# Preparation of a transformer layer: low parts of the weights shared out anew, key tasks between the value tiles, rows turned stream by stream, last additions on VectorE

## The edit

Low pieces are dealt by kind: GpSimd makes pieces 0 and 1 of cq, all four of kd in layer 0 and pieces 0 and 1 of kd in layer 1, and VectorE the others. High pieces come two at a time. The ukv halves now stand ahead of the uq halves, and a vd tile follows every second ukv half. The ada8 chunk of either layer is summed in the merge (in layer 1 it was there before). The chunks have other slots, and ada5 is loaded early into the slot that lies on the value buffer. `hidden_t` and `hidden` go by streams (latent, then context), four banks a stream with two column blocks in each, and begin when a stream's first tile is normed. The last additions are all VectorE's. Hunks left out below are the same change in ScalarE's `hidden`, the calls of `low_event`, and removed definitions.

```diff
@@ -153,18 +153,16 @@
 def layer_chunks(l):
+    prep = [(l, name, s) for name, s in (
+        ("ckv", 0), ("cq", 1), ("ada4", 2), ("kd", 3), ("ada5", 5), ("qd", 0), ("ada6", 2), ("vd", 1), ("ada7", 3), ("ukv", 0),
+        ("uq", 2), ("om", 0), ("od", 1), ("g0", 3), ("g2", 2), ("ada8", 5), ("ada9", 4), ("ada10", 5), ("ada11", 4))]
+    end = [(l, name, s) for name, s in (
+        ("out0", 5), ("out1", 3), ("back", None), ("shd", 4), ("shg", 0), ("shu", 1))]
+    gates = [(l, "g1", 3), (l, "g3", 2)]
     if l == 0:
-        order = [(0, f"ada{n}", n) for n in range(4)]
-        order += [(0, name, s) for name, s in (
-            ("ckv", 0), ("cq", 1), ("ada4", 2), ("kd", 3), ("ada5", 0), ("qd", 2), ("ada6", 1), ("vd", 0), ("ada7", 3), ("uq", 1),
-            ("ada8", 2), ("ukv", 0), ("om", 3), ("od", 2), ("g0", 1), ("g2", 0), ("ada9", 4), ("ada10", 5), ("ada11", 4))]
-        order += [(1, "ada0", 5), (0, "g1", 1), (0, "g3", 0), (1, "ada1", 4), (1, "ada2", 5), (1, "ada3", 4)]
-        order += [(0, "out0", 5), (0, "shd", 4), (0, "back", None), (0, "shg", 1), (0, "out1", 3), (0, "shu", 0)]
-        return order
-    return [(l, name, s) for name, s in (
-        ("ckv", 0), ("cq", 1), ("ada4", 2), ("kd", 3), ("ada5", 0), ("qd", 2), ("ada6", 1), ("vd", 0), ("ada7", 3), ("uq", 1),
-        ("ukv", 2), ("om", 3), ("od", 0), ("g0", 1), ("g2", 2), ("ada8", 4), ("ada9", 5), ("ada10", 4), ("g1", 1), ("g3", 2),
-        ("ada11", 5), ("out0", 5), ("shd", 4), ("back", None), ("shg", 1), ("out1", 3), ("shu", 0))]
+        return ([(0, f"ada{n}", n) for n in range(4)] + prep + [(1, "ada0", 5)] + gates +
+                [(1, "ada1", 4), (1, "ada2", 5), (1, "ada3", 4)] + end)
+    return prep + gates + end
 def mod_streams(l, n):
@@ -174,10 +172,10 @@
-ADA_PREP = [[(0, n) for n in range(4, 9)], [(1, n) for n in range(4, 8)]]
-ADA_MERGE = [[(0, n) for n in range(9, 12)] + [(1, n) for n in range(4)], [(1, n) for n in range(8, 12)]]
-PREP_STEPS = [[2] * 4 + [5] * 4 + [4] * 8 + [5] * 4, [2] * 4 + [4] * 2 + [2] * 4 + [4] * 2 + [0] * 4]
-MERGE_STEPS = [[8] * 14 + [0] * 2, [3] * 10 + [2] + [0] * 5]
+ADA_PREP = [[(l, n) for n in range(4, 8)] for l in range(DEPTH)]
+ADA_MERGE = [[(0, n) for n in range(8, 12)] + [(1, n) for n in range(4)], [(1, n) for n in range(8, 12)]]
+PREP_STEPS = [[1] * 4 + [5] * 4 + [2] * 8 + [6] * 4, [1] * 4 + [2] * 2 + [2] * 4 + [0] * 2 + [4] * 4]
+MERGE_STEPS = [[8] * 16, [3] * 10 + [2] + [0] * 5]
 FIRST_PE = 3 * P
@@ -194,18 +192,22 @@
 SPLIT = ("cq", "kd", "qd", "vd")
-DVE_LOWS = (0, 1)
-def split_pieces(l, i):
+def low_event(l, kind, p):
+    return "pool_wl" if p < {"cq": 2, "kd": 4 if l == 0 else 2}.get(kind, 0) else "dve_wl"
+def split_pieces(l, i, engine):
     nq = TILES if l < DEPTH - 1 else LTILES
     counts = (TILES, nq, TILES, nq)
     for kind, n in zip(SPLIT, counts):
         if i < n:
-            per = 4 // n
-            return [(kind, p) for p in range(per * i, per * (i + 1))]
+            when = {"act": (0, 0, 1, 1), "dve": (0, 1, 2, 3), "pool": (0, 0, 1, 2) if kind == "kd" else (0, 1, 2, 3)}[engine]
+            return [(kind, p) for p in range(4) if when[p] * n // 4 == i and (engine == "act" or low_event(l, kind, p) == engine + "_wl")]
         i -= n
     return []
@@ -217,9 +219,17 @@
     tasks += [("cq", t, 0) for t in range(nq)]
     tasks += [("kd", t, 0) for t in range(TILES)]
     tasks += [("qd", t, 0) for t in range(nq)]
-    late = [("uq", t, h) for t in range(nq) for h in range(2)]
-    late += [("ukv", t, h) for t in range(TILES) for h in range(2)]
+    late = [("ukv", t, h) for t in range(TILES) for h in range(2)]
+    late += [("uq", t, h) for t in range(nq) for h in range(2)]
     return tasks, late
+def values_after(l, i):
+    early, late = norm_tasks(l)
+    i -= len(early)
+    return i // 2 if 0 <= i < 2 * TILES and i % 2 else None
 def attention_units(l):
...
@@ -600,12 +607,16 @@
             def hidden_t(l, f):
                 nt = TILES if f == 0 else nq_of(l)
-                after(pe, "dve_xn", (l, f, nt - 1))
-                for k in range(KD):
-                    ps = bank_open(pe, ("hT", l, f, k))
-                    for t in range(nt):
-                        last = tp(ps[:, t * P:(t + 1) * P], XN[:, t, k * P:(k + 1) * P], ident)
-                    product(last, ("hT", l, f, k))
+                for s, c0, cn in streams(nt * P):
+                    ps = [bank_open(pe, ("hT", l, f, s, b)) for b in range(4)]
+                    t0, t1 = c0 // P, (c0 + cn) // P
+                    for t in range(t0, t1):
+                        after(pe, "dve_xn", (l, f, t))
+                        for k in range(KD):
+                            at = (k % 2) * cn + (t - t0) * P
+                            last = tp(ps[k // 2][:, at:at + P], XN[:, t, k * P:(k + 1) * P], ident)
+                            if t == t1 - 1 and k % 2:
+                                product(last, ("hT", l, f, s, k // 2))
             def project(l, kind, t, half):
...
@@ -668,20 +679,24 @@
                 after(pe, "dve_hT", (l, 0, KD - 2))
                 after(pe, "act_hT", (l, 0, KD - 1))
                 done = 0
+                e = len(early)
                 for i, (kind, t, half) in enumerate(tasks):
-                    if i == len(early):
-                        for tt in range(TILES):
-                            project(l, "vd", tt, 0)
-                            ada_columns(l, "prep", len(early) - 2 + tt)
-                        while done < i:
-                            task_t(l, done, tasks[done])
-                            done += 1
+                    if (kind, t, half) == ("ukv", 0, 0):
+                        after(pe, "act_T", (l, TILES - 1))
+                    if (kind, t, half) == ("uq", 0, 0):
                         after(pe, "act_T", (l, TILES + nq_of(l) - 1))
                     project(l, kind, t, half)
-                    if 2 <= i < len(early):
+                    if 2 <= i < e:
                         ada_columns(l, "prep", i - 2)
-                    elif len(early) + 2 <= i < len(early) + 4:
-                        ada_columns(l, "prep", i)
+                    elif kind == "ukv" and half and t:
+                        ada_columns(l, "prep", e + t - 1)
+                    elif kind == "ukv" and not half and t < 2:
+                        ada_columns(l, "prep", e - 2 + t)
+                    elif (kind, t, half) == ("uq", 0, 1):
+                        ada_columns(l, "prep", e + TILES - 1)
+                    tt = values_after(l, i)
+                    if tt is not None:
+                        project(l, "vd", tt, 0)
                     if i - T_LAG >= done:
                         task_t(l, done, tasks[done])
                         done += 1
@@ -1017,7 +1032,7 @@
                         sp.wait_ge(sem(f"y_gathered{t}"), 32)
                 if old is not None:
                     chunk_free(sp, *old)
-                elif s >= WSLOTS:
+                if s >= WSLOTS and name != "ada5":
                     after(sp, "pe_O", ("O", now, "d", nq_of(now) - 1))
                 src = source(l, name)
...
@@ -1223,17 +1240,8 @@
                 for i, (kind, t, half) in enumerate(tasks):
                     if kind == "ckv":
                         hidden_high(t)
-                    for piece in split_pieces(l, i):
+                    for piece in split_pieces(l, i, "act"):
                         split_high(*piece)
-                    if i == len(early):
-                        for tt in range(TILES):
-                            key = ("proj", l, "vd", tt, 0)
-                            ps = bank_read(act, key)
-                            sig(fn(VS[:, 1, tt, :], ps[:, :], ACT.Copy), "act_vd", (l, tt))
-                            last_read(key, "act_vd", (l, tt))
-                        while done < i:
-                            evac_t(done, tasks[done])
-                            done += 1
                     ps = bank_read(act, ("proj", l, kind, t, half))
                     if kind == "ukv":
                         sig(fn(VS[:, 0, t, 256 * half:256 * (half + 1)].rearrange("p (h d) -> p h d", h=4),
@@ -1242,6 +1250,12 @@
                         after(act, "dve_ss", (l, i - 2))
                     n = {"ckv": OFF_KD, "uq": 384}.get(kind, 512)
                     sig(fn(SQ[i % 2][:, 0:n], ps[:, 0:n], ACT.Square), "act_sq", (l, i))
+                    tt = values_after(l, i)
+                    if tt is not None:
+                        key = ("proj", l, "vd", tt, 0)
+                        ps = bank_read(act, key)
+                        sig(fn(VS[:, 1, tt, :], ps[:, :], ACT.Copy), "act_vd", (l, tt))
+                        last_read(key, "act_vd", (l, tt))
                     if i - T_LAG >= done:
                         evac_t(done, tasks[done])
                         done += 1
@@ -1529,7 +1543,7 @@
             def ada_work(l, phase, step):
```

(80 more changed lines are left out.)

## What the kernel has to compute

```python
mod = silu_c @ ada_w[l] + ada_b[l]                  # six modulation vectors; the context has its own
h = modulate(rms_norm(x, attn_norm_g[l]), shift, scale)
p = h @ w_in[l]                                     # ckv | kr | kd | vd | cq | qd | gates
kv = rms_norm(p_ckv, g) @ mla_w_ukv                 # MLA keys and values
q  = rms_norm(p_cq, g) @ mla_w_uq                   # MLA queries
kd, qd = rope(rms_norm(p_kd)), rope(rms_norm(p_qd)) # differential branch; vd are its values
x = x + g_a * (gates * (attend_mla, attend_diff) @ w_out)
f = modulate(rms_norm(x, ffn_norm_g[l]), shift, scale)
x = x + g_f * (shared expert + top 2 of 16 experts of f)
```

## Where the time went without the edit

| | us |
|---|---|
| median of 3 runs (lowest, highest) | 1799.43 (1798.06, 1803.52) |
| the profiled execution's own time, and its span | 1795.63, 1793.5 |
| busy: TensorE, VectorE, ScalarE, GpSimd | 1592.9, 1128.4, 806.6, 554.6 |
| VectorE busy in layer 0's and layer 1's preparation (44 to 247 and 1047 to 1212 us) | 126.08, 82.38 |
| one low piece of 128x1024: VectorE; GpSimd, by buffer | 1.33; 2.45 to 2.70 |
| one `ada_work` product-and-add of 128x512 on VectorE | 0.84 to 0.86 |
| first product of the query task in layer 1 starts at | 1074.77 |
| end-of-layer operations of VectorE: alone, and beside GpSimd's addition | 1.23 to 1.28, 3.12 to 3.25 |

### Its profile

How to read it: one execution, slowest core, us unless ns; L and a number is a source line. 1 busy time by engine, 2 the same in 40 slices (tenths; PEclk the granted TensorE clock), 3 DMA queues, 4 the chain that set the end, 5 groups by cost and what they waited for, 6 DMA issues and landing times.

```text
span 1793.5 us, 20932 instructions
## 1 busy us (share of the span) xinstructions
PE 1592.9 (89%) x7058; PEld 1175.3 (66%) x7058; DVE 1128.4 (63%) x1761; ACT 806.6 (45%) x1203; POOL 554.6 (31%) x479
## 2 busy tenths in 40 slices
PE   7888899799999898999999368789889889999993
PEld 3667557567654644888887256646787658888873
DVE  5577468756741324888888456437663438888883
ACT  2321255521100203888888343135421128888883
POOL 1565530000100010444444456460000104444442
PEclk9898999999999899999999679899899899999997
DMA  9242320124260063899998444230246087999982
GB/s 392 96 188 82 123 89 1 40 102 188 94 247 35 0 274 149 315 415 402 405 405 350 171 183 188 106 124 19 94 188 258 17 335 293 386 368 386 370 327 82
DMA packets 36629, 371.52 MB, mean 207 GB/s; under 512 B 4304, under 2 KB 4432, under 8 KB 16720
## 3 DMA queue, kind: packets, MB, share of 16 engines
q1 hardware_dynamic: 32672, 356.47, 50.7%
q0 software_dynamic: 3600, 13.11, 2.0%
q10 hardware_dynamic: 288, 1.05, 0.1%
HBM read 349.11 MB, written 21.50 MB: 207 GB/s over the span
## 4 chain that ended last, share of the span: by engine, by line
PE 72%; POOL 10%; DVE 9%; DMA 3%; issue 3%; ACT 2%; SPq 0%; DVEq 0%; POOLq 0%
PE PS L921 10%; PE PS L923 10%; PE PS L922 10%; PE PS L860 5%; PE PS L803 5%; PE PS L790 4%; PE PS L629 3%; PE PS L875 2%; POOL RR L2058 2%; PE PS L778 2%; PE PS L780 2%; PE PS L779 2%; POOL W_R L520 2%; PE PS L645 2%; PE PS L706 2%
## 5 line engine op out<-in xcount | busy, mean ns | idle before, releaser
L923 PE MATMUL PS<-VS_R,HT_R 128*128 128x512 f32 x768 | 302.0, 393 | 0.0
L1383 ACT ACTIVATE VS_R<-W 128x1024 fp32r<-128x1024 f32 x256 | 265.3, 1064 | 60.1 <-PE PS L923 52.6
L2132 POOL TENSOR_TENSOR W_R<-W,VS_R 128x1024 fp32r<-128x1024 f32 x64 | 162.1, 2533 | 324.3 <-ACT VS_R L1383 324.3
L1912 DVE TENSOR_TENSOR W_R<-W,VS_R 128x1024 fp32r<-128x1024 f32 x192 | 241.6, 1299 | 31.2 <-ACT VS_R L1383 29.0
L921 PE MATMUL PS<-VS_R,OT_R 128*128 128x512 f32 x512 | 203.7, 398 | 0.0
L922 PE MATMUL PS<-W_R,OT_R 128*128 128x512 f32 x512 | 200.9, 392 | 0.0
L923 PEld LDWEIGHTS PS<-VS_R,HT_R 128*128 128x128 f32 x768 | 145.7, 190 | 31.4
L921 PE MATMUL PS<-VS_R,HT_R 128*128 128x512 f32 x256 | 104.8, 409 | 8.1 <-DVE HT_R L1939 6.7
L922 PEld LDWEIGHTS PS<-W_R,OT_R 128*128 128x128 f32 x512 | 97.1, 190 | 19.5
L921 PEld LDWEIGHTS PS<-VS_R,OT_R 128*128 128x128 f32 x512 | 97.2, 190 | 19.3
L2113 POOL TENSOR_TENSOR QT<-STG 128x512 f32<-128x512 f32 (+1 forms) x16 | 21.4, 1340 | 245.9 <-DVE STG L1779 245.9
(11 more groups left out here) (268 smaller groups left out, 3433.4 us busy)
## 6 DMA issues: line engine op xcount, KB each, us to landing
W<-in_moe_w_gate SPq DMA_DIRECT2D x32, 2048.0 KB, 8.3
W<-in_moe_w_up SPq DMA_DIRECT2D x32, 2048.0 KB, 13.9
QT<-in_moe_w_down SPq DMA_DIRECT2D x16, 2048.0 KB, 9.9
KTM<-in_moe_w_down SPq DMA_DIRECT2D x16, 2048.0 KB, 9.6
W<-in_ada_w SPq DMA_DIRECT2D x12, 2048.0 KB, 8.8
W<-in_w_g SPq DMA_DIRECT2D x8, 2048.0 KB, 7.5
KTM<-in_ada_w SPq DMA_DIRECT2D x6, 2048.0 KB, 7.8
VS<-in_ada_w SPq DMA_DIRECT2D x5, 2048.0 KB, 12.1
```

What stands on the lines that cost most here:

```text
L923: last = mm(ps[:, :], xl[:, xs], wh[:, ws], start=False, stop=final)
L1383: fn(HIGH[p], ESLOT[3 * j + x][:, 1024 * p:1024 * (p + 1)], ACT.Copy).then_inc(e("e_high"), 1)
L1912: tt(ELOW[3 * j + x][:, cols], ESLOT[3 * j + x][:, cols], HIGH[p], ALU.subtract).then_inc(e("e_low"), 1)
L2132: gt(ELOW[3 * j + x][:, 3072:4096], ESLOT[3 * j + x][:, 3072:4096], HIGH[3], ALU.subtract).then_inc(e("e_plow"), 1)
```

## Timing with the edit

The kernel needs nearly the same time, 0.44% less.

The changed kernel took 1791.84 us in the median of 17 runs (1786.18 to 1797.66), the kernel before 1799.59 us in as many runs beside it. The ratio is 0.9956, 95% interval 0.9947 to 0.9965: faster by 7.8 us, where 50 were forecast.

What follows compares the result with a forecast made beforehand. The prediction took GpSimd to hold up TensorE in both layers' preparation. Preparation 55 us, seam 6, norms and end 2, less 3 for the merge, made 60, rounded down to 50: 1749 us, range 1728 to 1773.

Steps and rivals of the forecast that it cites:

- freeing GpSimd of low parts would take away TensorE's waits: Preparation of both layers: first query product some 8 us earlier, later waits mostly gone; 12 us of waits in layer 1.
- four value tiles of 5.5 us, set between the key halves, would cover eight of GpSimd's roots: Late tasks, said to run at GpSimd's pace, one root every 5 us: interleaving saves 12 us of pacing in layer 1.
- VectorE might become the releaser and make the kernel slower: Every task: VectorE, with more low parts and the extra merge chunk, holds TensorE; kernel takes 1812 us; slower given 0.03.
- the eighth modulation chunk would cost some 3 us of the merge of layer 0: Layer 0's merge: the chunk moved there costs up to 14 us of VectorE, mostly in gaps, say 3 us.
- additions on VectorE and turning by streams would save 6 us at the seam and 2 elsewhere: Layers' seam, where TensorE waits 35.1 us: about 6 us saved; the other norms and the end give 2 us.

## Review

### Why the prediction was wrong

The change was forecast to save 50 us, to 1749, in a range from 1728 to 1773; it saved 7.8, to 1791.84. The direction was right and the size was not. The main cause: the value tiles, put between the key halves, cost about 27 us where the forecast counted them as a gain. With the value tiles together again ahead of the key and query halves, the column sums that go with them among them, and the rest of the change kept, the kernel took 1765.1 us.

**That freeing GpSimd of low parts would take away TensorE's waits: right.** The new sharing of the low parts by itself, put on the kernel before (with ScalarE's high parts two at a time), made it 25 us faster (1773.5 us). The wait behind GpSimd's low parts in layer 1 fell from 22.7 to 2.0 us in the changed kernel. One row used for it was misread: the forecast took 1074.77 us for the start of layer 1's query products and expected them 8 us earlier. They begin at 1063.1, and the row at 1074.77 is where the chain of waits comes back to TensorE after the last of several pauses inside the first tile. In the changed kernel they begin no sooner (15.7 us after the start of the preparation in both kernels), but they pause less: the first query tiles (cq) take 15.1 us instead of 22.0 in layer 1.

**That four value tiles of 5.5 us, set between the key halves, would cover eight of GpSimd's roots: this step failed, and it was the costliest.** The late tasks did not all run at GpSimd's pace. In layer 1 of the kernel before, TensorE turned the halves of the queries every 4.9 us, behind GpSimd's rotations (L2039), and the halves of the keys every 2.2 us, with no wait:

```profile
1186.05 0.65 PE L659 MATMUL PS<-CST,STG 128*96 128x128 f32 x4 [2.50 <-POOL STG L2039]
...
1190.89 0.64 PE L659 MATMUL PS<-CST,STG 128*96 128x128 f32 x4 [2.49 <-POOL STG L2039]
...
1199.32 0.60 PE L659 MATMUL PS<-CST,STG 128*96 128x128 f32 x4
1199.75 1.88 PE L629 MATMUL PS<-W,OT 128*128 128x512 f32 x4
1201.47 0.60 PE L659 MATMUL PS<-CST,STG 128*96 128x128 f32 x4
```

So the value tiles went between the halves that GpSimd did not hold up, and the query halves came last, with nothing over them. The forecast meant to save 12 us in layer 1 by covering GpSimd's pace. The kernel before had 8.7 us there as waits of TensorE behind GpSimd's last steps of a half, and they were not covered: the changed kernel has 8.2, and 9.4 with the value tiles together. In layer 0 they were 5.6 us; there the changed kernel waits 5.1 us for VectorE's last step of a half instead. Three things came with the interleaving.

- A load lost its cover. The weight of the key halves (ukv) goes into the slot that the last query tile frees, at 141.22 us in layer 0, and the next product now needs it at once; TensorE waits 4.5 and 3.6 us for it in the two layers. With the value tiles together, 26 us of work stand between a load issued at that moment and its use. With this load brought forward to 111.17 us, in exchange with a modulation chunk, the kernel took 1784.8 us, 7 us less.
- VectorE's column sums of the modulation weights came between halves that TensorE wanted without delay. In layer 0 six sums take 4.09 us from 197.49 on, and TensorE's column product waits 3.05 us for them with the next query half behind it. All such waits there are 4.5 us in layer 0 and 5.1 in layer 1. With the value tiles together there are none after the last query tile. What the sums cost by themselves no run shows.
- The granted clock was lower. From the first differential query product to the first scores it was 0.91 in layer 0, against 0.97 with the value tiles together, and 8.2 of the 12.9 us lost there are longer busy time of the same products. In layer 1 it was 0.90 against 0.92, and 5.2 of 13.4 us.

Here is that place in the changed kernel, TensorE's timeline around the first query halves of layer 0:

```profile
195.89 2.75 PE L640 MATMUL PS<-W,OT 128*128 128x384 f32 x8
201.68 3.54 PE L594 MATMUL PS<-CST,OT 128*128 128x1 f32 x16 [3.05 <-DVE OT L1562]
205.09 1.07 PE L670 MATMUL PS<-CST,STG 128*96 128x128 f32 x4
205.95 5.24 PE L640 MATMUL PS<-W,OT 128*128 128x384 f32 x8
```

Eight products of 384 columns take 2.75 us before the pause and 5.24 us after it, near twice as long: the granted clock of the two stretches is 1.00 and 0.52, so 2.4 and 1.2 GHz. The Trainium skill says of this clock, in TensorE: Matmul & The Clock Gate (Part 1: The HAM clock gate), that "the default state is throttled, and activity releases the throttle"; the trace agrees, with the products slow behind the pause and 2.75 us again, at a granted clock of 1.00, for the eight that start at 211.46 us. The Trainium skill also says, in Perfetto Trace Analysis (Optimization Strategy), that where the most contended engine changes over time, interleaving such stretches may help. Here it cost 27 us, so for this kernel the measurement decides against it.

**That VectorE might become the releaser and make the kernel slower: it did become so in places,** with 9.2 us of waits for its low parts in layer 1 when these were moved alone, and 4.5 and 5.1 us for its column sums in the late parts of the two layers after the whole change; neither came near to outweighing the gain of moving the low parts.

**That the eighth modulation chunk would cost some 3 us of the merge of layer 0 (the stage of the gate products, behind the attention): this term was too small, since it left out the queue of loads.** The merge grew from 163.4 to 175.2 us in layer 0, and from 89.7 to 96.0 in layer 1, where no chunk was added. The larger part came by the order of loads: SyncE issues its loads in order, and the second pair of gate chunks stands behind a modulation chunk. In layer 0 that chunk now waits for one chunk more to be summed by VectorE (issued 66.4 instead of 46.8 us after the merge's start), in layer 1 it is newly ahead. With the gates put ahead of that chunk the kernel took 1781.7 us, 10 us less, and the merges 167.2 and 91.8 us. The 3.8 us that layer 0's merge still had over the old one are near the forecast 3, though no run takes the chunk alone out of the merge.

**That additions on VectorE and turning by streams would save 6 us at the seam and 2 elsewhere: right.** Alone on the kernel before they made it 8.5 us faster, and the seam, from ScalarE's last expert output of layer 0 to the first product of layer 1, went from 42.5 to 36.4 us. VectorE's operations of 128x1024 took 3.12 to 3.25 us beside GpSimd's addition and take 1.22 to 1.28 with it gone, so VectorE does three more additions and still ends after 14.9 us (1027.82 to 1042.76), where it took 17.5 before (1016.82 to 1034.34). The Trainium skill's GPSIMD Engine Reference (1. Specifications) has the two engines share their interfaces to SBUF, with contention when a VectorE instruction has two SBUF inputs; these rows agree. Two such operations of the kernel before, which began 0.15 us ahead of an addition of GpSimd, were not slowed (1.28 and 1.27 us).

**The account.** Against the kernel before: low parts -25, seam and norms -8.5, interleaving +27, the order of the gate loads +10, the extra chunk about +4 (a reading of the traces). That is +7.5, and -7.8 was measured. Of the 15 us between them, 13 are in the early tasks, where the whole change gains more than the low parts alone (67.1 against 76.8 us up to the differential queries in layer 0, 57.2 against 60.7 in layer 1). Whether they come from the new slots, the earlier loads or the fewer column sums was not told apart. The terms were measured on different kernels, each to 3 to 5 us, and that they add up is assumed.

### What to carry to other kernels

Ask first, task by task, whether there is a wait that a filler could cover: here the key halves had none. A filler put between short tasks helps only if everything else those tasks need is ready: ask of each one which load, and which sum on another engine, the filler used to cover while it stood in one block. When several parts of a change meet in one stretch, an unchanged length of that stretch says nothing of any of them; here 13 us gained and 13 us lost in each layer looked like no effect until one part was undone. Where one engine issues all loads in order, moving one chunk moves all behind it, so look at what stands behind the chunk that waits.

### What the runs showed of the hardware that was not expected

How much a short pause costs through the clock: 4.7 us more of idle time in layer 0's late stretch went with 8.2 us more of busy time for the same products. And a gate load that was issued 4 us later was ready for its first rounding 9 us later: counted from the merge's start, issue came at 66.7 instead of 62.6 us, and the rounding at 78.9 instead of 70.1. From issue to rounding it took 12.2 instead of 7.5 us, with a modulation chunk of 2 MB issued 0.4 us ahead of it; that this chunk is the reason is likely, but not tested alone.
